# Scores and S5 input products placed between the halves of a column tile, and the masking, exponentials, scan and weighting moved within their slot

## The diff under test

On PE, `scores` of the slot's item and `s5_in` move from behind the tile's projection to a place between its two halves. On ACT, `exps` moves from the end of the slot to a place ahead of `in_tile`, which copies the projected tile out of PSUM. On DVE, `masked` moves ahead of the slot's second `w_rest`, and `s5_scan` and `weighted` move from the end of the slot to ahead of the adaLN chunks. No instruction is added or removed.

```diff
--- before.py
+++ after.py
@@ -712,9 +712,11 @@
                             m.then_inc(w_used, 1)
                 m.then_inc(w_used, 2)
 
-            def proj(l, c, bank):
+            def proj(l, c, bank, between):
 
                 for half in range(2):
+                    if half:
+                        between()
                     split_ready(l * NS + c + half)
                     s = (c + half) % SPLIT
                     for kk in range(KH):
@@ -1042,10 +1044,17 @@
                             qk_cv.wait(pe, l, n - 2 - N_QK + 1)
                         else:
                             in_ev.wait(pe, l, n - 1)
+                    def between():
+
+                        if IN_TILE <= n < IN_TILE + 4:
+                            s5_in(*divmod(n - IN_TILE, 2))
+                        if 0 <= n - ITEM_TILE < NI:
+                            scores(n - ITEM_TILE)
+
                     if n == 0:
                         first_proj(l)
                     elif n >= 2:
-                        proj(l, 2 * n, n % 2)
+                        proj(l, 2 * n, n % 2, between)
                     if l and n == 1:
                         s5_b_transposes()
                     if l and n - 2 in S5_B:
@@ -1062,8 +1071,6 @@
                             compress(i)
                     if n == N_G + 2:
                         gate_columns()
-                    if IN_TILE <= n < IN_TILE + 4:
-                        s5_in(*divmod(n - IN_TILE, 2))
                     if n == CMP_TILE + N_CMP + 2:
                         compressed()
                     for i in range(6):
@@ -1073,8 +1080,6 @@
                         v_tokens(0)
                     if n == ITEM_TILE:
                         v_tokens(1)
-                    if 0 <= n - ITEM_TILE < NI:
-                        scores(n - ITEM_TILE)
                     if 0 <= n - ITEM_TILE - 1 < NI:
                         weights_t(n - ITEM_TILE - 1)
                     if 0 <= n - ITEM_TILE - 2 < NI:
@@ -1637,6 +1642,8 @@
                         for sm, count in ((st_in, UT), (st_out, 2 * UT), (st_own, UT)):
                             s.wait_ge(sm, (l + 1) * count * 16)
                     w_head(2 * n + AHEAD)
+                    if 0 <= n - ITEM_TILE < NI:
+                        exps(n - ITEM_TILE)
                     in_tile(n)
                     w_head(2 * n + AHEAD + 1)
                     if l:
@@ -1690,8 +1697,6 @@
                         vt_ev.by(s.activation(vtok[:, a, :, :, :].rearrange("p h s e -> p (h s e)"), ps[:, 4, :], ACT.Copy))
                     if 0 <= n - ITEM_TILE - 1 < NI:
                         weights_out(n - ITEM_TILE - 1)
-                    if 0 <= n - ITEM_TILE < NI:
-                        exps(n - ITEM_TILE)
                     if n - ITEM_TILE - 2 in (2, 5, 8, 11):
                         heads_out(n - ITEM_TILE - 2)
                     if n == ITEM_TILE + 1:
@@ -2287,6 +2292,8 @@
 
                 for k in range(0 if l else HT - 2, NT):
                     w_rest(2 * k + AHEAD)
+                    if 0 <= k - ITEM_TILE < NI:
+                        masked(k - ITEM_TILE)
                     if N_QK <= k < N_V:
                         qk_conv(k)
                     w_rest(2 * k + AHEAD + 1)
@@ -2295,8 +2302,10 @@
                     if k == GLU_TILE + 2:
                         glu_z.wait(v, l, 4)
                         glu_y.by(tt(mix[:, T_U:T_U + 4, :], mix[:, T_U:T_U + 4, :], glu_z_t, ALU.mult))
+                    if IN_TILE + 1 <= k < IN_TILE + 7:
+                        s5_scan(*divmod(k - IN_TILE - 1, 3))
                     if 0 <= k - ITEM_TILE < NI:
-                        masked(k - ITEM_TILE)
+                        weighted(k - ITEM_TILE)
                     for j in range(ada_share(N_IN[l], k - 1), ada_share(N_IN[l], k)):
                         u = U_IN[l] + j // ACH
                         ada_chunk(u, j % ACH)
@@ -2323,10 +2332,6 @@
                         s5_phases()
                     if k == (S5_B[1] + 2 if l else HT + 5):
                         s5_phases_cos()
-                    if IN_TILE + 1 <= k < IN_TILE + 7:
-                        s5_scan(*divmod(k - IN_TILE - 1, 3))
-                    if 0 <= k - ITEM_TILE < NI:
-                        weighted(k - ITEM_TILE)
                     if k == ITEM_TILE + 2:
                         gate_chain()
                     if k == NT - 2:
```

## The program it belongs to

```python
def reference(x, c, ...):
    cs = jax.nn.silu(c)
    for l in range(DEPTH):                       # DEPTH = 2, SEQ = 256, D_MODEL = 2048
        mod = (cs @ w_ada[l] + b_ada[l]).reshape(B, 6, D)
        sh1, sc1, gt1, sh2, sc2, gt2 = [mod[:, i][:, None, :] for i in range(6)]
        h = rmsnorm(x, g_pre_mix[l]) * (1.0 + sc1) + sh1
        y = hybrid_mixer(h, ...)
        x = x + gt1 * rmsnorm(y, g_post_mix[l])
        h = rmsnorm(x, g_pre_ffn[l]) * (1.0 + sc2) + sh2
        y = conv_ffn(h, f_w_up[l], f_conv_w[l], f_conv_b[l], f_w_down[l])
        x = x + gt2 * rmsnorm(y, g_post_ffn[l])
    return x

def hybrid_mixer(h, ...):
    proj = (h @ w_in).astype(f32)                # the input projection
    m_qk, m_v, m_o, m_i, m_f, s_u, n_q, n_kv, n_g = jnp.split(proj, offs, axis=-1)
    y_m = mlstm_group(m_qk, m_v, m_o, ...)
    y_s = s5_group(s_u, ...)                     # diagonal state space: input products, scan, output products
    ...
    y_n = nsa_group(q, k_cmp, kv[:, :, 1], k_slc, kv[:, :, 3], k_win, kv[:, :, 5], gates, ...)
    y = jnp.concatenate([y_m, y_s, y_n], axis=-1)
    return y @ w_out

# nsa_group, for each block of 128 queries, three kinds (compressed, selected, window), each of this form:
        s = jnp.einsum('btkgd,bnkd->bkgtn', qb, kw) * scale
        p = jax.nn.softmax(jnp.where(wmask, s, NEG_INF), axis=-1)
        o_win = jnp.einsum('bkgtn,bnkd->btkgd', p, vw)
        ...
        o = gb[..., 0:1] * o_cmp + gb[..., 1:2] * o_slc + gb[..., 2:3] * o_win
```

## Baseline

| what | value |
|---|---|
| time, median of 3 runs | 2498.87 us (2486.29 to 2501.22) |
| span of the profiled execution | 2483.5 us |
| PE busy over the span | 2352.4 us (95%) |
| DVE busy | 1889.1 us (76%) |
| ACT busy | 1300.4 us (52%) |
| 335 to 380 us (layer 0, item slots): PE / DVE / ACT busy | 42.31 / 36.24 / 27.95 of 45 us |
| 380 to 425 us (layer 0, item slots): PE / DVE / ACT busy | 45.00 / 37.42 / 29.24 of 45 us |
| 1530 to 1580 us (layer 1, item slots): PE / DVE / ACT busy | 48.16 / 32.58 / 29.22 of 50 us |
| 1580 to 1630 us (layer 1, item slots): PE / DVE / ACT busy | 50.00 / 27.14 / 32.45 of 50 us |
| PE waiting for `weighted` (lines 1006 and 1008), 1340 to 1640 us | 3.4 + 0.5 us |

### Profiler output for the unedited kernel

One profiled execution on the slowest core, in us unless ns is written; L12 is line 12 of the kernel. 1 busy time (PEld: TensorE's weight loads), 2 busy tenths in 40 slices (PEclk: granted clock), 3 DMA queues, 4 the chain that ended last, 5 costly groups with the idle time before them and its releaser, 6 DMA issues.

```text
span 2483.5 us, 39825 instructions
## 1 busy us (share of the span) xinstructions
PE 2352.4 (95%) x13810; PEld 2046.7 (82%) x13810; DVE 1889.1 (76%) x2757; ACT 1300.4 (52%) x2104; POOL 227.6 (9%) x384
## 2 busy tenths in 40 slices
PE   5898999979999999999989999999799999999998
PEld 3788888768888888888869998887688888888886
DVE  7988988889889999766678976568996666655555
ACT  5265556545454545444458556654655555454444
POOL 2110111111111111000001130001010000000000
PEclk8999999989999999999999999999899999999999
DMA  9998878777989999777765764359596555556554
GB/s 389 398 348 304 287 236 260 274 299 276 356 322 327 328 341 333 268 263 271 274 224 167 258 232 164 122 200 389 204 360 210 191 188 188 192 186 191 192 193 152
DMA packets 197048, 643.03 MB, mean 259 GB/s; under 512 B 27249, under 2 KB 49905, under 8 KB 190913
## 3 DMA queue, kind: packets, MB, share of 16 engines
q1 hardware_dynamic: 125058, 421.72, 47.7%
q0 software_dynamic: 51264, 205.04, 23.4%
q10 hardware_dynamic: 20608, 14.72, 1.9%
HBM read 626.68 MB, written 14.71 MB: 258 GB/s over the span
## 4 chain that ended last, share of the span: by engine, by line
PE 76%; DVE 12%; DMA 6%; ACT 4%; issue 2%; SPq 1%; ACTq 0%; DVEq 0%; POOLq 0%
PE ps L1237 25%; PE ps L741 18%; PE ps L1238 12%; PE ps L724 9%; DMA ring<-stream 4%; DVE w_lo L1844 4%; PE ps L1118 3%; DVE ada_w L1850 2%; DVE mix L1844 2%; PE ps L789 2%; ACT w_hi L1298 1%; DMA ada_w<-ada_d 1%; DVE mix L1850 1%; SPq L543 1%; PE ps L1023 1%
## 5 line engine op out<-in xcount | busy, mean ns | idle before, releaser
L1844 DVE TENSOR_TENSOR w_lo<-ring,w_hi 128x1024 fp32r<-128x1024 f32 x720 | 881.7, 1228 | 480.2 <-ACT w_hi L1298 478.0
L1298 ACT ACTIVATE w_hi<-ring 128x1024 fp32r<-128x1024 f32 x720 | 761.5, 1059 | 820.7 <-PE ps L1238 375.1
L1237 PE MATMUL ps<-hT,w_hi 128*128 128x512 f32 x2688 | 941.2, 396 | 0.3 <-DVE w_lo L1844 0.2
L1238 PE MATMUL ps<-hT,w_lo 128*128 128x256 f32 x2688 | 749.8, 279 | 0.0
L1237 PEld LDWEIGHTS ps<-hT,w_hi 128*128 128x128 f32 x2688 | 504.5, 188 | 122.5 <-DVE w_lo L1844 0.9
L1238 PEld LDWEIGHTS ps<-hT,w_lo 128*128 128x128 f32 x2688 | 506.3, 188 | 0.0
L1850 DVE SCALAR_TENSOR_TENSOR ada_w<-ada_w,cs_row 128x1024 f32<-128x1024 f32 (+1 forms) x332 | 406.1, 1257 | 15.2 <-DMA ada_w<-ada_d 15.1
L724 PE MATMUL ps<-hT,w_hi 128*128 128x256 f32 x2176 | 407.7, 289 | 6.6 <-DVE w_lo L1844 5.0
L724 PEld LDWEIGHTS ps<-hT,w_hi 128*128 128x128 f32 x2176 | 343.5, 194 | 17.5 <-issue 15.1
L724 PE MATMUL ps<-hT,w_lo 128*128 128x256 f32 x1088 | 309.8, 285 | 0.0
L613 POOL DMA_DIRECT2D ada_w<-ada_d x256 | 135.2, 528 | 1059.2 <-DVE ada_w L1850 1053.2
(11 more groups left out here) (311 smaller groups left out, 2375.9 us busy)
## 6 DMA issues: line engine op xcount, KB each, us to landing
ring<-stream SPq DMA_DIRECT2D x746, 512.0 KB, 4.5
ada_w<-ada_d POOLq DMA_DIRECT2D x320, 512.0 KB, 6.4
ada_w<-ada_d POOLq DMA_DIRECT2D x12, 1024.0 KB, 9.3
ada_lo<-ada_d POOLq DMA_DIRECT2D x10, 1024.0 KB, 13.1
ada_hi<-ada_d POOLq DMA_DIRECT2D x10, 1024.0 KB, 10.9
mix<-stream SPq DMA_DIRECT2D x14, 512.0 KB, 15.7
xs<-x SPq DMA_DIRECT2D x2, 2048.0 KB, 10.5
s_in_w<-mix ACTq DMA_DIRECT2D x8, 512.0 KB, 4.6
```

The lines of the kernel that those rows point to most:

```text
L1237: pe.matmul(ps[:, bank, :], w_hi[:, s, ks], hT[:, k, :, :], start=k == 0, stop=False)
L1238: m = pe.matmul(ps[:, bank, SEQ:2 * SEQ], w_lo[:, s, ks], hT_hi[:, k, :], start=False, stop=k == KT - 1)
L1298: s.activation(w_hi[:, c % SPLIT, :], ring[:, at % RING, :], ACT.Copy).then_inc(hi_ready, 1)
L1844: return v.tensor_tensor(o, a, b, op)
```

## On the chip

The kernel now needs 1.3% more time.

| | before | changed |
|---|---|---|
| time, median | 2496.57 us (2486.29 to 2501.22, 4 runs) | 2524.51 us (2522.52 to 2537.67, 4 runs) |
| time of the profiled execution | 2486.29 us | 2526.15 us |
| span of the profiled execution | 2483.5 us | 2524.3 us |
| ratio | 1 | 1.0127, 95% interval 1.0097 to 1.0158 |

The change made the kernel about 28 us slower by the medians. The ratio is estimated from all the executions; the quotient of the two medians alone is 1.0112. The two spans differ by 40.8 us, because the profiled execution before is the fastest of its four and about 10 us under their median. So the two traces tell where the time went, and the medians how much. Each trace is one execution: slots 12 to 18 of layer 0, which no kernel of this document changes, took 49.6 to 53.4 us in the eight traces, so a difference of 2 or 3 us in one stretch of layer 0 decides nothing by itself.

What follows compares the result with a forecast made beforehand. PE was taken to set the pace before the change, and DVE in layer 0's item slots after it. DVE's stall of 20 us less about 5 us of PE's waits gave 15 us slower: 2514 us, range 2487 to 2535.

Steps and rivals of the forecast that it cites:

- DVE becomes the pace of layer 0's item slots: Layer 0's item slots: DVE's slot grows from 9.6 to 11 us or more, costing 17 to 24 us over 12 slots.
- its three terms: DVE's wait behind `masked` per layer 0 item slot: `exps` 1.6 us, `in_tile` 0.38 us, `w_head` 1.05 us; about 3.1 us.
- The two tiles of split weights held ahead could absorb the stall: Projection: weights split ahead absorb DVE's stall, only PE's saved waits remain, about 2488 us; no separate chance given.
- PE's waits for `weighted`: PE's waits of 5.0 and 2.1 us in layer 0, 3.9 us in layer 1: at most 11 us recoverable, about 5 counted.
- Layer 1's item slots, even or a little gained: Layer 1's item slots: with 3.1 us more a slot DVE stays about level with PE; some of 3.9 us is gained.
- The S5 moves as even: S5 slots: the scan comes ahead of the chunks, but PE asks for it half a tile sooner; no net cost.
- The sum: Whole kernel: 20 us for DVE's stall, less about 5 us of PE's waits, makes it 15 us slower.
- A change within 1%: Whole kernel: time stays within 1% of before, given chance 0.58.
- a loss over 1%: Whole kernel: slower by over 1%, given chance 0.34.

## Afterwards

### Why the prediction was right, and where it was not

**The main cause.** The kernel is slower mainly because, in layer 0's attention slots, DVE now stands idle while ACT works: behind the masking its next instructions (the convolution and the remainder of the second weight chunk) need ACT's exponentials, tile copy and weight rounding, and its independent adaLN chunks come only after them. DVE's idle time in these 13 slots went from 16.6 to 39.1 us, 30.9 us of it directly behind the masking where there was none before, and the slots went from 129.1 to 149.5 us. With the exponentials alone put back behind the tile copy and the weight rounding, the slots took 125.7 us, and the kernel's ratio to before fell from 1.0127 to 1.0031. With the chunks alone put into the gap, they took 131.7 us. With the S5 products and the scan left in their old places, they still took 150.7 us, and the kernel was 1.07% slower. The second cause is the S5 moves, which made the kernel 0.61% slower by themselves.

**DVE becomes the pace of layer 0's item slots, 17 to 24 us.** The mechanism is right, and so is the total: 20.4 us. The idle time behind the masking was forecast as 3.1 us a slot (its three terms, 1.6, 0.38 and 1.05 us, add up to 3.0) and came to 30.9 us over 12 items, 2.6 us an item. Slots of 11 us or more were forecast, and they came to 149.5 / 13 = 11.5 us. That the total fits so well is partly luck, as one term was somewhat too large and another was left out.

What was left out is how PE passes the stall on. PE's idle time grew by only 10.9 us. The other 9.5 us of PE's account are the same matmuls, run longer at a lower granted clock. After a stall of 3.34 us (340.83 to 344.17 us, with PE waiting for the maximum of `masked`) the clock of the changed kernel's next window was 0.65, and the projection's `w_lo` matmuls took 0.41 instead of 0.28 us until it rose again. The windows of four microseconds (the granted clock is the third value from the end):

```profile
336.00:340.00 4.00, 3.56 (x25) 3.08 (x26) 3.93 (x9) 0.00 (x0) 1.06 (x2) 1.00 0.50 167
340.00:344.00 4.00, 0.83 (x7) 0.62 (x6) 3.72 (x11) 0.00 (x0) 0.00 (x0) 1.00 0.71 230
344.00:348.00 4.00, 3.83 (x14) 3.37 (x15) 2.14 (x5) 3.85 (x12) 0.00 (x0) 0.65 0.41 131
348.00:352.00 4.00, 4.00 (x29) 3.46 (x28) 3.90 (x10) 0.24 (x1) 0.53 (x1) 0.93 0.40 131
```

0.65 is a mean over two levels, 1.2 and 2.4 GHz: the granted clock was 1.00 from 344.0 to 345.1 us, 0.50 from 345.3 to 348.5 us, and 1.00 from 348.7 to 352.0 us. The Trainium skill, in "TensorE: Matmul & The Clock Gate", section "What's actually happening", lists these two states, with an idle TensorE in the lower one. The trace agrees on the two levels. The lower one did not stand in the stall itself, though, but behind it: from 340 to 344 us PE was busy for only 0.83 us, and the granted clock was still 1.00.

**The two tiles of split weights held ahead could absorb the stall (the strongest way to the other side, about 2488 us).** They did not: PE's idle time rose all the same. A likely reason, which no run tested, is that a store of two tiles bridges a single late slot, and here a wait of 1.8 to 3.4 us came behind every one of the twelve maskings. The Trainium skill, in "PSUM — Partial Sum Buffer", section "Engine vs sequencer instructions", calls the queues of ScalarE, VectorE and GpSimdE strict FIFO. The trace agrees: the chunk of 375.64 us, which needed nothing of ACT, stood behind the 2.60 us wait.

**PE's waits for `weighted`, up to 11 us, about 5 us of them gained.** Missed. In layer 0's item slots they grew from 7.1 to 10.2 us, and 7.6 us joined them in which the scores, now in the middle of the tile, waited for the masking of the item before. The gain exists only where DVE isn't late: with the exponentials put back, layer 0's item slots were 3.4 us and layer 1's 4.8 us shorter than before the change, 8.2 us in all.

**Layer 1's item slots, even or a little gained.** Nearly: 125.1 to 127.8 us, a loss of 2.7 us. DVE has no chunks there: before the change it already waited 23.8 us for the exponentials behind the masking, so the gap was not new, and its idle time of 52.4 us (48.3 us before) is mostly slack. Even there PE waited 4.7 us for DVE instead of 3.9 us.

**The S5 moves as even.** This is the term that was mis-sized: zero was forecast. The S5 slots took 14.5 us more between the two traces, and with the S5 products and the scan moved and everything else as before, the kernel was 0.61% slower (2512.92 us). The forecast set the scan's earlier place against PE's earlier demand, as if only the difference of the two mattered. But a wait ahead of a tile's second half holds back more than a wait behind it. In slot 20 PE waited 5.4 us instead of 3.4 us, now in the middle of the tile, and ACT then waited 12.5 us at one stroke to copy the tile, where its longest such wait had been 1.8 us. With that slot's products alone put back behind the tile, slots 18 to 22 of layer 0's trace were at 38.5 us again (44.4 us with all four between, 38.3 us before). The time of the whole kernel did not show that gain (0.58% slower than before, against 0.61%), so how the 0.61% comes about is only in part shown. Part of the rest is seen in layer 0's slots 22 to 27: with the scan ahead of the chunks they took 51.1 to 52.6 us and PE waited 6.1 to 7.3 us in them for transfers of the S5 output weights, and with the scan in its old place 46.7 to 48.6 us and 2.7 to 4.1 us.

The sum was forecast as 15 us slower and came out at 28 us, 2524.51 us against 2514 in a range of 2487 to 2535. A change within 1% was called likelier than a loss over 1%; with 1.27% (0.97 to 1.58%) it was the latter. The difference is the S5 term, nothing in the forecast and 14 us by the medians when those moves were made alone, and PE's waits, of which 5 us were to be gained: the item moves alone cost 20 us by the medians against the forecast 15. How much of the medians' 28 us each part has is less sure than its share of the traces, as the two parts alone cost 0.61% and 1.07% and together 1.27%.

### What to carry to other kernels

When work moves ahead on an engine, read off what the instructions directly behind it wait for: if those waits run through a second engine that must first finish the moved work, the two engines take turns, and independent work (here, the adaLN chunks) has to stand in the gap. Put on the second engine what others wait for most (copies, weight rounding) ahead of the long link of a chain, as with the exponentials here: one call's place was worth three quarters of the loss. Insert work into the middle of a matmul group only where its operands are surely ready, since a wait there holds back the whole group's result and everything that needs it.

### What was not expected of the hardware

Nearly half of the loss in layer 0's item slots (9.5 of 20.4 us), in PE's account, was not idle time but matmuls at the lower clock. The granted clock was 0.93 over the slots, 0.91 with the item moves alone, and 0.99 with the exponentials put back, where the same 869 or 870 matmuls were busy for 131.44, 133.23 and 121.47 us. In the changed kernel it was 0.50 in stretches at 328, 345, 362 and 444 us, each behind waits of PE of 1.8 to 3.5 us. But not every such wait had one behind it: after one of 2.5 us that ended at 424.97 us it stayed at 1.00, and with the exponentials put back so it did after one of 3.1 us. So a stall's price on PE can be its own length or well over it.

Executions of one kernel on the same chip spread over 0.6% (2488.23 to 2503.57 us for the kernel before in one series), as much as several of the effects asked about here, so the stretches of the traces decided more than the medians. Where the two disagreed, as for slot 20's products, the trace shows only where time went in one execution.
